# Product of u's mixed rows with the gelu moved from VectorE to GpSimd, through a ring of four f32 tiles, with all row statistics of the convolution in the same stage

### What is the reference?

```python
h = rmsnorm(x, g_norm1) * (1.0 + sc1) + sh1
proj = h @ w_in + b_in
z, glu_in, gates = jnp.split(proj, [2 * W_A, 2 * W_A + 2 * W_B], axis=-1)
u, v = jnp.split(jax.nn.gelu(z), 2, axis=-1)
v = layernorm(v, ln_v_g, ln_v_b)
mixed = einsum('gts,bcsgd->bctgd', tril(w_s), chunks(v)) + b_s      # 128 positions in a chunk
a = (u * mixed) @ w_pa + b_pa
cv = causal_depthwise_conv(ga * sigmoid(gb))                        # width 31
bb = silu(layernorm(cv, ln_c_g, ln_c_b)) @ w_pb + b_pb
x = x + gt1 * ((sigmoid(g_a) * a + sigmoid(g_b) * bb) @ w_o)
x = x + gt2 * ffn(rmsnorm(x, g_norm2) * (1.0 + sc2) + sh2)          # SwiGLU
y = rmsnorm(x, g_final)
```

### Which lines change?

VectorE no longer multiplies. Its scaled and biased mixed rows go into a new ring of four f32 tiles in SBUF, `UT`, instead of back into PSUM, and GpSimd multiplies `UT` with the gelu and writes `nB`. The semaphore `v_u` now counts the scaled rows, and the new `p_u` the products: ScalarE's gelu tiles and the `UT` tiles come free by `p_u`, TensorE's banks of mixed rows by `v_u`, and branch A's matmuls on `nB` wait for `p_u`. All 17 row statistics of the convolution now lie between the units of u, one after every second unit, and none in branch A. Three of the panel loads on GpSimd's queue go out between its products.

```diff
+    UT = [at(f"ut{i}", [128, 512], F32, OFF_S + i * 2048) for i in range(4)]
...
@@ pe_program, branch A
             if br == 0:
-                e.wait_ge(v_u, 32 + 2 * st)
+                e.wait_ge(p_u, 32 + 2 * st)
@@ act_program, stage u
             if u >= 4:
-                e.wait_ge(v_u, u - 3)
+                e.wait_ge(p_u, u - 3)
             act(UG[u % 4][:, 0:w], bank((4, 5, 0, 1)[u % 4])[:, 0:w], AF.Gelu_apprx_tanh, bias=vcol(j, R_BIN)).then_inc(a_ug, 1)
@@ dve_program, stage u
-            n = seq.on(stt(pm[:, 0:np_, :], pm[:, 0:np_, :], vcol(j, R_LVG), BT[0][:, j, :].unsqueeze(1).to_broadcast([128, np_, 128]),
-                           ALU.mult, ALU.add))
+            ut = t3(UT[u % 4], w)
+            if u >= 4:
+                e.wait_ge(p_u, u - 3)
+            ins = stt(ut[:, 0:np_, :], pm[:, 0:np_, :], vcol(j, R_LVG), BT[0][:, j, :].unsqueeze(1).to_broadcast([128, np_, 128]),
+                      ALU.mult, ALU.add)
             if st == 4:
-                n = seq.on(stt(pm[:, 2, :], pm[:, 2, :], vcol(j, R_LVG), BT[1][:, j, :], ALU.mult, ALU.add))
-            e.wait_ge(a_ug, u + 1)
-            e.wait_ge(v_seq, n)
-            tt_(nB[:, t:t + nt, j, :], pm, t3(UG[u % 4], w), ALU.mult).then_inc(v_u, 1)
-            if u % 3 == 2 and u < 33:
-                conv_stats(u // 3)
+                ins = stt(ut[:, 2, :], pm[:, 2, :], vcol(j, R_LVG), BT[1][:, j, :], ALU.mult, ALU.add)
+            ins.then_inc(v_u, 1)
+            if u % 2 == 1 and u < 34:
+                conv_stats(u // 2)
@@ dve_program, branch A
                 if u < 6:
-                    conv_stats(11 + u)
+                    pass
                 elif u < 8:
                     e.wait_ge(p_rsc, 2)
+                    e.wait_ge(p_u, NG)
                     conv_rows(0, 2 * (u - 6))
@@ pool_program
-        for n in range(16, 26):
+        for n in range(16, 23):
             free(n)
             load(n)
+
+        for u in range(NG):
+            pair, st, j = unit(u)
+            w = BLK[st][1]
+            t, nt = TB[st]
+            e.wait_ge(v_u, u + 1)
+            e.wait_ge(a_ug, u + 1)
+            e.tensor_tensor(out=nB[:, t:t + nt, j, :], in0=UT[u % 4][:, 0:w].rearrange("p (a t) -> p a t", t=128),
+                            in1=UG[u % 4][:, 0:w].rearrange("p (a t) -> p a t", t=128), op=ALU.mult).then_inc(p_u, 1)
+            if u in (12, 22, 32):
+                n = 22 + u // 10
+                free(n)
+                load(n)
         e.wait_ge(v_stc, NTT)
```

More of the change, by code:

```diff
@@ L282, in build @@
     pe_bt = sem("pe_bt"); a_bsb = sem("a_bsb"); v_bt = sem("v_bt")
-    pe_u = sem("pe_u"); pe_mix = sem("pe_mix"); a_ug = sem("a_ug"); v_u = sem("v_u"); v_stc = sem("v_stc"); p_rsc = sem("p_rsc")
+    pe_u = sem("pe_u"); pe_mix = sem("pe_mix"); a_ug = sem("a_ug"); v_u = sem("v_u"); p_u = sem("p_u"); v_stc = sem("v_stc"); p_rsc = sem("p_rsc")
     pe_g = sem("pe_gate"); pe_l = sem("pe_proj"); a_sg = sem("a_gate"); v_ab = sem("v_ab")
```

### Where does the old version spend its time?

The page is one execution under the profiler, slowest core; times in us unless marked ns, Lnnn a source line. Parts: engine busy times, 40 slices in busy tenths (PEclk is TensorE's granted clock), DMA queues, the critical chain, the costliest instruction groups (busy, mean ns, idle before and its releaser), DMA issues.

```text
span 1224.5 us, 19281 instructions; the slowest of 8 cores (1219.1 to 1224.5 us)
## 1 busy us (share of the span) xinstructions
PE 1151.0 (94%) x7058; PEld 625.6 (51%) x7058; DVE 588.7 (48%) x966; ACT 378.9 (31%) x610; POOL 110.3 (9%) x219
## 2 busy tenths in 40 slices
PE   1699999987999999999999999999999999999997
PEld 1456453357555565555554555555544355555443
DVE  0346434759898645344446761312145422221677
ACT  2354122348333365621225651111100011111222
POOL 3111103420000100000111110000000100000000
PEclk9889999989999999999999999999999999999999
DMA  9964939322410212056667034422110251121132
GB/s 182 229 158 70 191 74 250 76 44 35 81 20 16 52 36 36 14 161 103 104 104 189 1 56 81 71 31 35 31 18 1 39 99 35 31 35 14 69 121 120
DMA packets 43730, 95.25 MB, mean 78 GB/s; under 512 B 21588, under 2 KB 22868, under 8 KB 42968
## 3 DMA queue, kind: packets, MB, share of 16 engines
q0 software_dynamic: 13536, 51.39, 26.0%
q1 hardware_dynamic: 28664, 36.87, 10.0%
q10 hardware_dynamic: 1440, 5.77, 1.4%
HBM read 129.80 MB, written 17.04 MB: 120 GB/s over the span
## 4 chain that ended last, share of the span: by engine, by line
PE 82%; DVE 5%; DMA 5%; ACT 3%; issue 3%; POOL 1%; DVEq 0%; ACTq 0%; POOLq 0%; SPq 0%
PE ps L361 73%; PE ps L452 5%; DMA W<-wp 3%; PE ps L358 3%; ACT sqj L698 1%; DMA csd<-cvs 1%; DVE ps L881 1%; PE ps L447 1%; DVE X L881 1%; DMA xin<-xc 1%; DVE ps L884 1%; DVE st L987 1%; ACT xnb L698 1%; POOL rstd L1272 1%; DVE cvt L881 0%
## 5 line engine op out<-in xcount | busy, mean ns | idle before, releaser
L361 PE MATMUL ps<-h,W 128*128 128x384 bf16 (+1 forms) x1760 | 327.0, 348 | 4.4 <-DVE X L881 4.4
L361 PE MATMUL ps<-hT,W 128*128 128x384 bf16 (+1 forms) x1600 | 320.5, 351 | 4.6 <-DVE hT L887 4.2
L361 PEld LDWEIGHTS ps<-h,W 128*128 128x128 bf16 x1760 | 172.2, 98 | 155.9 <-issue 7.3
L361 PEld LDWEIGHTS ps<-hT,W 128*128 128x128 bf16 x1600 | 154.8, 99 | 133.8 <-issue 12.4
L881 DVE TENSOR_TENSOR act<-ps,sg 128x384 bf16<-128x384 f32 (+1 forms) x110 | 67.2, 611 | 255.3 <-PE ps L361 251.8
L698 ACT ACTIVATE sg<-ps 128x384 f32<-128x384 f32 (+1 forms) x110 | 58.7, 534 | 350.6 <-PE ps L361 350.5
L361 PE MATMUL ps<-W,act 128*128 128x512 bf16 x748 | 161.8, 379 | 0.0
L361 PEld LDWEIGHTS ps<-W,act 128*128 128x128 bf16 x748 | 73.2, 98 | 88.0
L1234 POOL DMA_DIRECT2D W<-wp x86 | 46.4, 548 | 687.9 <-PE ps L361 644.9
L881 DVE TENSOR_TENSOR ps<-ps,GT 128x1024 f32<-128x1024 f32 x51 | 62.9, 1233 | 75.6 <-PE ps L361 75.6
L698 ACT ACTIVATE sgt<-ps,vecT 128x384 bf16<-128x384 f32 (+1 forms) x80 | 49.4, 623 | 158.9 <-PE ps L361 122.0
(11 more groups left out here) (104 smaller groups left out, 964.0 us busy)
## 6 DMA issues: line engine op xcount, KB each, us to landing
W<-wp POOLq DMA_DIRECT2D x82, 512.0 KB, 9.6
X<-xc SPq DMA_DIRECT2D x17, 512.0 KB, 16.3
y<-X SPq DMA_DIRECT2D x17, 512.0 KB, 2.6
xin<-xc SPq DMA_DIRECT2D x15, 512.0 KB, 8.9
xg<-stg ACTq DMA_DIRECT2D x8, 576.0 KB, 11.5
x<-xg SPq DMA_DIRECT2D x8, 576.0 KB, 7.5
adaw<-wada POOLq DMA_DIRECT2D x4, 1024.0 KB, 25.0
taps<-wp POOLq DMA_DIRECT2D x3, 512.0 KB, 11.7
```

Source lines behind the costliest of these rows:

```text
L361: return e.matmul(out, lhsT=lhsT, rhs=rhs, start=k == 0, stop=k == last)
```

### What were the times without the change?

| | |
|---|---|
| time, median of 3 runs | 1229.57 us |
| lowest | 1228.61 us |
| profiled execution, its own time | 1225.56 us |
| span of its slowest core | 1224.5 us |
| spans of the 8 cores | 1219.1 to 1224.5 us |
| granted TensorE clock, mean of each core | 0.985 to 0.990 |
| busy: TensorE, VectorE, ScalarE, GpSimd | 94%, 48%, 31%, 9% of the span |
| stage u in the trace | about 314 to 384 us |

### What did the forecast say?

The prediction took TensorE to bound stage u, with VectorE close behind and 3.1 us of waits to win. It summed 1229.6 - 3.1 = 1226.5 us, between 1222.5 and 1233, provided GpSimd's products stayed below TensorE's pace.

### Faster or slower?

About level: a run takes 0.33% less time than it did.

| | before | after |
|---|---|---|
| time, median | 1228.59 us | 1224.63 us |
| ratio, with its 95% interval | | 0.9967 (0.9957 to 0.9977) |
| span of the slowest core in the trace | 1224.5 us | 1222.9 us |
| stage u: first matmul on the mixed rows to first matmul of branch A on `nB` | 70.3 us | 66.4 us |
| branch A: its first to its last matmul on `nB` | 131.3 us | 131.0 us |

The change makes the kernel faster by 0.33%, which is 2.8 to 5.3 us by the interval. Of the seven runs of each kernel one was much slower than the rest, 1343.4 and 1365.5 us, and all ratios here leave such slow runs out. The two stretches are differences of start times in the trace; each is the same to 0.1 us on all eight cores. Stage u gives back 3.9 us, branch A 0.3 us.

The account below looks back on a forecast made before the run.

Parts of the forecast that it names:

- The sum: Whole kernel: 1229.6 - 3.1 = 1226.5 us.
- its main term: Stage u: TensorE's waits for VectorE's product, 3.1 us in three places, should go.
- the start: Whole kernel: the time before the change, put at 1229.6 us, from which the gain was subtracted.
- TensorE sets the pace, VectorE follows closely: Stage u, 314 to 384 us: TensorE busy 35.22 + 31.71 of 70 us, VectorE 64.8 us; only 3.1 us open.
- A bank that is freed sooner: Stage u: a bank of mixed rows comes free after the scaling alone; no separate size given.
- the lighter queue: Stage u: VectorE loses products of 13.4 + 11.1 us, gains statistics of 7.7 us, leaving about 48 us in 70.
- The price on GpSimd: Stage u: 40 products take 37 us at the one-input price, 74 us at twice it; something between expected.
- the slower end: Stage u: GpSimd at twice its one-input price paces TensorE, about 1238 us; 4% chance of slower by over 2%.
- 0.2 at most: Early branch A: TensorE busy 27.83 of 28 us, so removing the statistics returns 0.2 us at most.

### Why was the prediction right, and where its reading was not?

**The main cause.** In stage u VectorE, not TensorE, set the pace of the kernel before: between the first units and the last it scaled, multiplied and took 11 row statistics without ever waiting for TensorE, which stalled behind it three times. It had also begun 2.8 us late, since 16 bias tiles stood in its queue ahead of the first scaling; what that delay alone is worth was not tested. With the products gone to GpSimd the stage takes what TensorE needs, 66.4 us in place of 70.3, and the measured ratio of 0.9967 is 2.8 to 5.3 us of 1229. Two runs isolate it. With the product moved alone, and the statistics where they had been, the stage took 66.4 us, ratio 0.9970. With the product left on VectorE and the 11 statistics of the stage left out instead, it also took 66.4 us, ratio 0.9972. So the work in VectorE's queue was the cause, whether it is the products or the statistics that leave it.

**The sum was right, its main term a little small.** The prediction removed TensorE's 3.1 us of waits for the product from 1229.6 us and forecast 1226.5 us; it became 1224.6 us. Of the 1.9 us between them, 1.0 us is the start, since the kernel before took 1228.6 us in seven runs, and most of the rest is this term: the stage became 3.9 us shorter, not 3.1. The 3.1 us is what the trace shows as idle between a matmul's modelled end and the next start. Read from start to start, the three stalls cost 0.95, 1.21 and 1.42 us, 3.6 in all, and a few delays of a tenth make up the rest.

**"TensorE sets the pace, VectorE follows closely" was wrong.** TensorE's 67 busy us of 70.3 against VectorE's 65 suggested it. But VectorE had no wait on TensorE, ScalarE or GpSimd between the first units and the last, and the rest of its time was gaps of about 0.1 us ahead of instructions that need the result just made. The proof is a run with the product on VectorE and six statistics more in the stage: they lengthened it by 8.6 us, where six of them take 9.1 us from start to start, so that next to nothing was hidden, and the kernel took 1237.1 us, ratio 1.0064. The forecast did not suffer from this, and not by luck: TensorE's open time bounds the gain whichever of the two sets the pace, as TensorE was the next limit. For a change that adds work to VectorE the same reading would have gone wrong, as that run shows.

**A bank that is freed sooner was no gain by itself.** The prediction counted it beside the lighter queue. With the ring of f32 tiles kept and the product put back on VectorE the stage took 70.4 us and the ratio was 1.0009 (0.9999 to 1.0019): the scaling that frees the bank stands in the same queue behind the products and statistics.

**The price on GpSimd was the open term, and lay near its low bound.** The prediction bracketed the 40 products between 37 and 74 us against a stage of 70. They took 1.157 us for 512 elements and 0.913 us for 384, together 39.9 us, and GpSimd waited 28.1 us for VectorE's rows; so the slower end, a ring that fills up behind GpSimd until TensorE is paced by it, did not come: ScalarE waited for GpSimd once, for 0.9 us, and TensorE never. The Trainium skill, GPSIMD Engine Reference, section 3.1, gives 4.5 us for a two-input add on 2048 f32 elements, from which 1.1 us for 512 was estimated; the trace agrees with 1.157 us, although one input and the output are bf16 here.

**The statistics taken out of branch A returned 0.3 us, not "0.2 at most".** Branch A went from 131.3 to 131.0 us, and with the statistics put back there it took 131.4 us. The gain is one stall: the first transposes of the convolution's rows held up the next matmul for 1.24 us before and 0.88 us after, because the statistics, and GpSimd's reciprocal roots behind them, are ready before they are wanted. Moving the statistics is only free since the product has left: with both on VectorE the stage took 78.9 us.

### What carries over to other kernels?

Where two engines look nearly equally busy, ask the list of waits which of them never waits: that one sets the pace, even at 93% busy as here, and work taken from it shortens the stage only down to the other engine's length (66.4 us in three different kernels here). Read a stall from start to start against an undisturbed neighbour, since the idle time shown can be shorter than what is lost (1.25 against 1.42 us here). Moving work to an idle engine can cost it more than it saved its old one (39.9 against 24.5 us here) and still pay, and the room that it leaves can then take work that would otherwise lengthen the stage.

### What did the runs show of the hardware beyond what was expected?

GpSimd's products did not slow VectorE down, though both read and write SBUF in the same stage. VectorE's scaling of 512 columns took 748 ns on average with the products running beside it and 746 ns without, into PSUM in the kernel before and into the same SBUF ring in the run with the product back on VectorE; its statistics took 680 ns with and without. GpSimd's products were never run without VectorE beside them, so that the other direction is not shown; with VectorE busy 53.7 and 45.6 us of the 66.4 they took 1157 and 1155 ns. The Trainium skill, SBUF — State Buffer, section "Who interferes with whom", says that a VectorE instruction with at most one SBUF input, outside the 2-port modes, does not contend with GpSimd; the scaling has one tensor from PSUM and one from SBUF (and one value per partition), the statistics one from SBUF, and the trace agrees with the numbers just given. No run here has a VectorE instruction with two SBUF inputs beside GpSimd's products, so that the other half of the rule isn't shown.

GpSimd's price of an element went by the operation. From 384 to 512 elements a partition its product rose from 913 to 1157 ns, 1.9 ns an element; from 1 to 17 elements its power rose from 648 to 3091 ns, 153 ns an element.

```profile
L1275 POOL TENSOR_TENSOR rstd<-var,negh 128x1 f32<-128x1 f32 x51 | 33.1, 648 | 8.2 <-POOL var L1273 0.9
...
L1349 POOL TENSOR_TENSOR rsc<-var,negh 128x17 f32<-128x17 f32 x1 | 3.1, 3091 | 0.1
```

VectorE's product of 512 columns cost the same from either memory: 692 ns with its f32 input in PSUM, and 693 ns with it in the SBUF ring, in the run with the product back on VectorE.
